# The third group of late columns moved into the values' last quarter, and the values copied in another order of tiles

**Profile.** One profiled execution on the slowest core, in us unless ns is written; L12 is line 12 of the kernel. 1 busy time (PEld: TensorE's weight loads), 2 busy tenths in 40 slices (PEclk: granted clock), 3 DMA queues, 4 the chain that ended last, 5 costly groups with the idle time before them and its releaser, 6 DMA issues.

```text
span 569.8 us, 6508 instructions; the slowest of 8 cores (565.1 to 569.8 us)
## 1 busy us (share of the span) xinstructions
PE 544.0 (95%) x2498; PEld 387.3 (68%) x2498; DVE 404.2 (71%) x627; ACT 216.0 (38%) x255; POOL 90.3 (16%) x67
## 2 busy tenths in 40 slices
PE   2999999999999999989999999999999899999996
PEld 0334667768888888859888664455568667888885
DVE  3378668675759989343699889841229989988984
ACT  4648432210000020142211244434457568677762
POOL 0000043322424534000000100072090000000000
PEclk9999999999999999999999999999999999999999
DMA  8997822220520320679782699998769999999940
GB/s 218 329 325 267 252 89 75 74 75 0 208 71 18 148 75 16 205 206 323 275 299 90 202 311 345 336 333 285 251 238 298 348 334 339 342 340 337 338 180 37
DMA packets 21407, 125.80 MB, mean 221 GB/s; under 512 B 2176, under 2 KB 4352, under 8 KB 7680
## 3 DMA queue, kind: packets, MB, share of 16 engines
q1 hardware_dynamic: 19648, 120.62, 63.0%
q10 hardware_dynamic: 1728, 4.76, 2.9%
HBM read 124.85 MB, written 0.52 MB: 220 GB/s over the span
## 4 chain that ended last, share of the span: by engine, by line
PE 83%; DVE 8%; DMA 5%; ACT 2%; issue 1%; SPq 0%; DVEq 0%; ACTq 0%
PE ps L740 15%; PE ps L742 15%; PE ps L741 15%; PE ps L830 9%; PE ps L879 8%; DVE raw_lo L1754 4%; DMA raw<-in_w 4%; PE ps L633 2%; PE ps L611 2%; PE ps L641 2%; PE ps L921 2%; PE ps L947 2%; DMA xr<-in_xc 2%; PE ps L691 1%; PE ps L897 1%; PE ps L898 1%
## 5 line engine op out<-in xcount | busy, mean ns | idle before, releaser
L1754 DVE TENSOR_TENSOR raw_lo<-raw,raw_hi 128x2048 fp32r<-128x2048 f32 x41 | 93.5, 2290 | 9.1 <-ACT raw_hi L1106 8.0
L1106 ACT ACTIVATE raw_hi<-raw 128x2048 fp32r<-128x2048 f32 x41 | 78.5, 1915 | 15.8 <-PE ps L742 13.4
L830 PE MATMUL ps<-raw,ho 128*128 128x512 f32 x144 | 66.0, 601 | 2.5 <-DMA raw<-in_w 2.5
L740 PE MATMUL ps<-h_hi,whi 128*128 128x512 f32 x128 | 52.4, 409 | 0.7 <-DVE h_lo L1426 0.5
L830 PEld LDWEIGHTS ps<-raw,ho 128*128 128x128 f32 x144 | 26.1, 190 | 38.4 <-issue 34.9
L742 PE MATMUL ps<-h_hi,wlo 128*128 128x512 f32 x128 | 50.0, 390 | 0.0
L741 PE MATMUL ps<-h_lo,whi 128*128 128x512 f32 x128 | 49.8, 389 | 0.0
L879 PEld LDWEIGHTS ps<-ho,raw 128*128 128x128 f32 x384 | 47.0, 190 | 3.8 <-issue 3.8
L879 PE MATMUL ps<-ho,raw 128*128 128x130 f32 (+1 forms) x384 | 47.5, 282 | 0.0
L740 PE MATMUL ps<-whi,h_hi 128*128 128x512 f32 x112 | 43.7, 390 | 0.0
L742 PE MATMUL ps<-whi,h_lo 128*128 128x512 f32 x112 | 43.6, 389 | 0.0
(11 more groups left out here) (254 smaller groups left out, 1001.1 us busy)
## 6 DMA issues: line engine op xcount, KB each, us to landing
raw<-in_w SPq DMA_DIRECT2D x98, 1024.0 KB, 12.2
mod_w<-in_w SPq DMA_DIRECT2D x8, 1024.0 KB, 22.3
xr<-in_xc SPq DMA_DIRECT2D x8, 512.0 KB, 13.5
a_b<-in_bias ACTq DMA_DIRECT2D x8, 320.0 KB, 9.7
raw<-in_w SPq DMA_DIRECT2D x2, 512.0 KB, 12.7
xr<-in_xc SPq DMA_DIRECT2D x1, 1024.0 KB, 11.2
modr<-in_gbias ACTq DMA_DIRECT2D x1, 1024.0 KB, 14.4
w_sb<-in_w SPq DMA_DIRECT2D x1, 768.0 KB, 15.3
```

The source lines that it names most:

```text
L740: mmul(o, a_hi, b_hi, start=start, stop=False)
L830: mm = mmul(o, x[:, k0 + k, :], place[:, k * width:(k + 1) * width], start=start and k == 0, stop=stop and k == n - 1)
L1106: return nc.scalar.activation(o, i, f, **kw)
L1754: tt(raw_lo[SLOT[WHERE[kind, i]]][:, :], place[:, :], hi_place(kind, i)[:, :].bitcast(F32), ALU.subtract).then_inc(s_lod, 1)
```

**Timings so far.**

| | us |
|---|---|
| time before, median of 2 runs | 571.17 |
| profiled execution, its own time | 571.67 |
| its span on the slowest core (core 2) | 569.8 |
| spans of the 8 cores | 565.1 to 569.8 |
| TensorE busy | 544.0 (95%) |
| VectorE busy | 404.2 (71%) |
| ScalarE busy | 216.0 (38%) |
| chain that ended last: TensorE | 83% |
| chain that ended last: VectorE | 8% |
| chain that ended last: DMA | 5% |

**Reference program.**

```python
mx = (jax.nn.silu(c) @ w_mod[l] + b_mod[l])[:, None, :]
sh1, sc1, g1, sh2, sc2, g2 = jnp.split(mx, 6, axis=-1)
hx = modulate(rmsnorm(x, g_norm1[l]), sh1, sc1)
hc = modulate(rmsnorm(ctx, g_norm1[l]), csh1, csc1)
px = hx @ w_in[l]
q = rmsnorm(split_heads(px[..., OFF_Q:OFF_K]), q_gain[l])
k = rmsnorm(split_heads(px[..., OFF_K:OFF_V]), k_gain[l])
v = split_heads(px[..., OFF_V:OFF_HY])
kv_c = hc @ w_in[l][:, OFF_K:OFF_HY]
...
attn_x = na_latent(q, k, v, kc, vc, rpb[l])
x_mix = run_mixer(px, attn_x, make_filt(x.shape[1]))
x = x + g1 * x_mix
x = x + g2 * swiglu(modulate(rmsnorm(x, g_norm2[l]), sh2, sc2), w_ffn_in[l], w_ffn_out[l])
```

**Modification.** Between the two halves of the values' last quarter TensorE now turns the third sum of late chunks into columns, which it did before only after the quarter. ScalarE copies value tiles 0, 1, 4 and 5 as soon as each is summed, once the third quarter has been read, and tiles 2, 3 and 6 after all seven. The second turn of keys, which needs banks 2 and 3, therefore waits for six copies instead of four.

```diff
@@ tensor, keys and values @@
                     else:
                         for i in range(2):
+                            if (part, sub, i) == (1, 3, 1):
+                                late_columns(2)
                             for t in range(KEYT):
                                 mm = kv_tile(part, sub, i, t)
@@ tensor, turns of the keys @@
-            late_columns(2)
             pe.wait_ge(s_kn, 1)
             for c in range(NB):
                 b = KT_BANK[c]
                 if c < 3:
-                    pe.wait_ge(s_vev, (2, 4, KEYT)[c])
+                    pe.wait_ge(s_vev, (2, 6, KEYT)[c])
@@ scalar @@
-            for t in range(KEYT):
-                act.wait_ge(s_vmm, KEYT)
+            act.wait_ge(s_wused, 6)
+            for t in (0, 1, 4, 5):
+                act.wait_ge(s_vmm, t + 1)
+                copy(v_tok[:, t, :], bank(KV_BANK[t])).then_inc(s_vev, 1)
+            act.wait_ge(s_vmm, KEYT)
+            for t in (2, 3, 6):
                 copy(v_tok[:, t, :], bank(KV_BANK[t])).then_inc(s_vev, 1)
```

**Outcome.** Run time stayed within half a per cent, down by 0.42%.

| | before | after |
|---|---|---|
| time, median | 571.2 us (22 runs) | 568.64 us (23 runs) |
| ratio to before | | 0.9958 (95%: 0.9945 to 0.9971) |
| profiled execution, its own time | 571.67 us | 567.53 us |
| spans of the 8 cores | 565.1 to 569.8 us | 563.4 to 565.7 us |
| TensorE busy | 544.0 us (95%) | 543.0 us (96%) |

The change took 0.42% (0.29% to 0.55%) off, which is 2.4 us of 571.2.

What follows compares the result with a forecast made beforehand. TensorE was taken as the limit, with three short holes; 1.79 us of query chunk wait plus 0.5 to 0.7 us before the turns made about 2.4 us, nearly all expected at the end: 568.9 us, range 567.1 to 571.1 us.

Steps and rivals of the forecast that it cites:

- The early columns start the load in time: Values' last quarter: VectorE starts late chunk 6 some 4.8 us earlier, second query chunk lands near 245.7 us, TensorE's 1.79 us hole goes.
- The copies no longer hold up the turns: Turns of the keys: four value copies run beside the sums, saving 0.5 to 0.7 us of 0.96 us of TensorE idle time.
- the sum: Forecast total of TensorE time saved, the query chunk wait and the idle time before the turns: about 2.4 us.
- The size of the wait: Before the second query chunk: TensorE stands idle 1.79 us until that chunk has landed, all of which goes.
- Nearly all of it reaches the end: Chain behind the change: mostly TensorE, with loads its own progress releases, so nearly all of about 2.4 us shows: 568.9 us.
- The slower way: Stretches where DMA is the limit: earlier loads collide with others, a core gives back 2.4 us and loses a little: 571.8 us.

**Why the prediction was right, and which terms were off.**

The forecast was 568.9 us (567.1 to 571.1), and 568.64 us was measured against 571.2, a ratio of 0.9958 (0.9945 to 0.9971). The main cause is that VectorE begins late chunk 6 earlier, by 4.8 us, which frees the buffer of the second query chunk earlier, so that TensorE no longer waits for that load, while the copies of the values are moved off the path that this makes critical. From the start of the last value product to the start of own chunk 0, called the stretch below, TensorE takes 2.04 us less in the mean over the cores, with the columns counted in both kernels: 0.93 us is the wait for the load, 0.27 us the break it made, 0.77 us the copies, and the rest a late start of own chunk 0 on two cores.

- **The early columns start the load in time: right.** The forecast was that VectorE would start late chunk 6 some 4.8 us earlier and the wait for the second query chunk would go. Late chunk 6 started 4.43 us before the last value product instead of 1.28 us behind it; with the product itself 0.91 us later that is 4.8 us. The wait was 0.39 to 1.79 us by core before (0.93 in the mean) and is zero on all eight. With both parts of the change but late chunk 6 held until the values are summed, TensorE waited 1.4 to 2.7 us for the load again, and the time was 1.0006 (0.9988 to 1.0024) of before, on a chip where the whole change made 0.998 (0.9956 to 1.0003). These intervals overlap; the mean span over the cores was 586.7 us against 585.1 with the whole change and 586.4 before, with standard errors of 0.2 to 0.3 us. The gain was gone.
- **The copies no longer hold up the turns: right, a little undersized.** Forecast were 0.5 to 0.7 us, with a few tenths left before the second turns and nothing before the third. There is 0.41 us before the second and nothing before the third. The first query chunk started 4.83 us after the last product, and starts 3.15 us after it plus 0.91 us of columns, so 0.77 us are gained. Of these 0.55 are idle time (0.96 less 0.41), as forecast; the other 0.22 are no idle time in the profile and were not in the sum: the turns and columns stand in rows with fewer breaks.
- **The size of the wait: mis-sized for the average core.** The sum took 1.79 us, which is core 2's alone, the slowest core of that execution. The mean over the cores is 0.93 us. That the sum came close to the measured time all the same is in part luck, as the next item tells.
- **The restart: missing from the sum.** The two query chunks without their wait take 6.87 us when they run through (242.94 to 249.81) and took 7.14 when they were broken (245.14 to 254.07, less 1.79). So a wait costs TensorE 0.27 us beyond what the profile counts as wait. On core 2 the terms give 1.79 + 0.27 + 0.77 = 2.83 us, the difference of its stretches (15.34 less 12.51); with the mean wait they give 1.97 of the 2.04 us, and the last 0.07 are the late start of own chunk 0 on cores 5 and 1, which the sum did not have either. The forecast of 2.4 us lies between, and the misses partly cancelled.
- **Nearly all of it reaches the end: right.** From own chunk 0 to the end the cores took 313.4 to 314.8 us before and 313.4 to 314.3 after, and the mean span fell by 2.2 us. The slower way, by which earlier loads collide with others later, was not seen.
- **What the sum did not tell: its parts do not add.** It read as two independent savings. Each part was made alone on a chip with a mean granted clock of 0.95. The copies reordered alone brought the first query chunk 1.5 us forward, and the wait for the second grew to 2.0 to 3.2 us (0.4 to 1.8 before), for a ratio of 1.0028 (1.0006 to 1.0049). The columns moved alone removed the wait for the load, and the turns then stood 1.27 us before the first copies, which the columns had hidden in part, so that the stretch was 0.35 us shorter instead of 2.04, for a ratio of 1.002 (0.9995 to 1.0044). Together, on the same chip, they made 0.998 (0.9956 to 1.0003). Each part uncovers the wait that the other removes.

The columns alone came out 0.2% slower than before in time, although their stretch was shorter. Their mean granted clock was lower too, 0.9463 against 0.9482, and in the executions of the kernel before the mean span fell by about 6 us for each 0.01 of clock. Put at the same clock by that line, an estimate, the columns alone are 0.65 us faster, the whole change 2.1 us faster, the copies alone as fast as before, and both parts with late chunk 6 held back 0.2 us slower.

Not settled: why the clock was lower with the columns alone and with the whole change; and the time of either half on a chip at full clock, which no run gave.

**What to carry to other kernels.**

When an engine that looks idle and harmless waits for a small read by the busy one (here 9 us of VectorE for 0.8 us of TensorE), follow what its next step frees: the buffer, the load into it, and who reads that load. Place the small read as soon as its input is ready, and then look at what had been hiding behind it, since that becomes the next wait. Take the size of a DMA wait over all cores, not from the slowest core alone, and where two waits stand in a row on one path, look whether removing one only lengthens the other, as each half did here.

**What the runs showed of the hardware.**

- **Some waits of 2.0 us and more were followed by half the clock.** With the copies alone in the new order, the eight products behind waits for the load of 2.01 to 3.17 us took 5.2 to 5.4 us instead of 3.70 on five cores. With late chunk 6 held back a core ran at a granted clock of 0.50, the level of 1.2 GHz, for 6 us after a wait of 2.67 us and took 6.78 us for them, and another took 5.15 us after 2.57 us. It did not follow from the length alone: a core with a wait of 3.23 us kept a granted clock of 1.00 and took 3.70 us. No wait for this load up to 1.95 us was followed by it. All this was on the two chips of lower clock; on the chip at full clock the longest wait for this load was 1.79 us. The Trainium skill, page "TensorE: Matmul & The Clock Gate", section "Part 1: The HAM clock gate", says that the array falls to 1.2 GHz when it has been idle and rises with activity; the rows of 0.50 agree with the level, in some cores and not in others.
- **The chips differed by 3.5%.** The same kernel before took 571.2 us at a mean granted clock of 0.999, and 591.6 and 591.4 us on two other chips, where the clock was 0.94 to 0.96 and 0.94 to 0.98 by core. The changed kernel on the first of them stood at 0.81 to 0.83 in the windows of core 0 from 500 to 560 us, and at 1.00 up to 140 us. On the first of the two the ratio of the change was 0.998 (0.9956 to 1.0003), where it was 0.9958 (0.9945 to 0.9971) at full clock.
- **On the chip of 591.6 us two kernels without the wait for the load had slightly less clock.** There the mean granted clock was 0.9482 in the kernel before, 0.9468 with the change and 0.9463 with the columns alone, and again 0.9482 with the change and late chunk 6 held back. On the chip at full clock it was 0.999 before and after. The copies alone, which wait longer but whose products ran in part at half the clock, had 0.9453. No run shows what lowers it.
- **A broken row of products costs more than the break.** Eight products before a wait and eight after it took 7.14 us without the 1.79 us of wait, and sixteen in a row 6.87, at full clock. The profile counts a wait from the end that it models for the last product, so part of the 0.27 us can be that end.
- **The load's time differs by core in the same place.** The same 1 MB into the same buffer took 4.62 us on core 6 and 6.02 us on core 2 before the change, starting 4.16 us after the last value product's start on both, and this alone makes the wait 0.39 or 1.79 us.
